# Constant-tile matmuls in five pauses of TensorE, in a two-layer hybrid diffusion step

## Chip, cores and metric

The kernel runs on one NeuronCore of a Trainium2 chip. The metric is the device time of one execution in microseconds (us), as the median of several runs. Times inside the kernel come from one profiled execution, counted from the start of its span. An fp32 matmul of the program leaves two records in the trace, one for each of its passes, so a row with x24 is 12 matmuls of the program.

## The reference

One inference step of a network with two layers, over 128 context tokens and 256 latent tokens of width 1024. What matters here:

```python
for l in range(DEPTH):                      # 2 layers
    m = split(silu(c) @ w_ada[l] + b_ada[l], 6)          # shift, scale, gate, twice
    h = rmsnorm(x, g_mix[l]) * (1 + m[1]) + m[0]
    op = even_mixer(h) if l % 2 == 0 else odd_mixer(h)   # conv + attention, or gated MLP
    x = x + m[2] * op
    h = rmsnorm(x, g_ffn[l]) * (1 + m[4]) + m[3]
    x = x + m[5] * moe(h)                                # 16 experts, best group, top 2 in it
y = rmsnorm(x, g_final)
```

`moe` scores every token for 16 experts (the router), takes the two best of the best group of four, and adds `w2[e] @ (silu(w1[e] @ h) * (w3[e] @ h))` of both, weighted.

## The kernel before

All tensors are fp32. Activations are held transposed, 128 channels by 384 tokens to a tile, eight tiles for the width. The program of each engine is written out by hand in one order, and semaphores tie the engines together. PSUM is eight banks, given out in a fixed order; `opened(key)` waits until the bank's earlier product was taken, `closed` counts a product as full. Weights come through a ring of slots in SBUF, filled from SyncE's queue in order as soon as the slot's last user is done.

The stretches that the change touches, in order of time:

- **Head.** `norm(0)` makes the mean of squares of the input: a matmul of `share[:, 0, :]` (a 128x128 tile that holds 1/1024 everywhere) with the sum of six squares (L1720, waits for `s_acc`), and one with the last square (L1722). `lead_row(0)` and `lead_turn(0)` make the first adaLN columns (L1667, L1674). Then `lead_ev` runs the first six columns of the even layer's input projection (L1765), one pair of input tiles at a time, as the normed tiles `hT` become ready (ACT L778, VectorE L1090). The remaining `lead_row(j)` stand between the pairs.
- **Router**, in `dispatch(l)`, once per layer. After the last shift products (`shifted(1)`, L1934, operands of 8 rows) TensorE waits for `s_mask`, the choice of experts that VectorE works out, and then counts the places (`slots`, L1964 to L1968). VectorE turns them into selection tiles, and `first_rows` (L1983) gathers the first pass's tokens by matmul with these tiles: 12 matmuls, then the table of places (L1991, L1999), then 12 more. GpSimd fetches the next passes' rows by that table (L653), and the passes over the experts begin (L2079 up, L2093 down).
- **Behind the passes**, in `moe(l)` and `moe_add(l)`, once per layer. TensorE waits until the last pass's sums were copied (`s_y0`, `s_y1`), reads a count (L2141) and skips a rare path (`experts_all`). `moe_add` opens the eight banks, multiplies the last pass's rows by their weights (L2148, 8 matmuls of 384 columns), and adds for each of three token tiles, when its sum of gathered rows is there (`s_sum`, from VectorE L1031), 8 matmuls with the identity (L2152). VectorE then adds the eight banks to the residual `xT` (L1031), and the next norm follows.

Of the kernel before, what the change touches and what calls it, by code (L numbers as in the profile page):

```python
# [18 lines left out]
P = 128  # L19
# [3 lines left out]
T = TP + TS  # L23
# [24 lines left out]
PASSES = PLACES // P  # L48
# [178 lines left out]
def build(nc, a, out):  # L227
    ctx = ExitStack()
    with ctx:
# [39 lines left out]
        share = sb("share", [P, 3, P])  # L269
# [148 lines left out]
        s_comb, s_mask, s_index, s_hstored = sem("combine_ready"), sem("mask_ready"), sem("index_ready"), sem("h_stored")  # L418
# [38 lines left out]
        def moe_bank(l, role):  # L457
            return bank[(role + role_of(l)) % BANKS]
# [1139 lines left out]
        def _(pe):  # L1598
            def opened(*key):

                n = PRODUCT_AT[key]
                if n >= BANKS:
                    emptied(PRODUCTS[n - BANKS])
                return bank[n % BANKS]
# [107 lines left out]

            sq_at = [0]

            def norm(q):
                if q in ADDED:
                    sq_n[0] += KD
                    ps = opened("norm", q)[:, 0:T]
                    pe.wait_ge(s_acc, (ADDED.index(q) + 1) * ADDS)
                    pe.matmul(ps, share[:, 0, :], acc[:, :], start=True, stop=False)  # L1720
                    pe.wait_ge(s_sq, sq_n[0])
                    closed(pe.matmul(ps, share[:, 0, :], sq[:, (KD - 1) % 4, :], start=False, stop=True), "norm", q)  # L1722
                else:
                    sq_at[0] = 0
                    mean_squares(("norm", q), KD, 0)
# [24 lines left out]
                transposed(("ev_in", n), weights(("ev_in", n // 6), 768), n % 6, hT)  # L1750

            lead_ps = [opened("ev_in", n) for n in range(6)]
            w = ring[:, HOME["ev_in", 0][0], :].rearrange("p (k n) -> p k n", n=768)

            def lead_ev(k, tiles):
# [41 lines left out]
            for t in range(NKEY // P):  # L1797
                ps = opened("v_up", t)
# [4 lines left out]
            for h in range(HEADS):  # L1803
                ps = opened("q_up", h)
# [3 lines left out]
            for j in range(HEADS // 2):  # L1808
                ps = opened("k_up", j)
# [96 lines left out]
            def dispatch(l):  # L1906
# [42 lines left out]
                ps = bank[bank_of(("norm", 2 * l + 1))[0]]  # L1949
# [7 lines left out]
                    tr = pe.transpose(ps_router[:, t * P:t * P + P], logit_t[:, t * P:t * P + P], ident[:, :])  # L1957
                tr.then_inc(s_logits, 1)
                shifted(1)
                pe.wait_ge(s_mask, l + 1)  # L1960
                pe.wait_ge(s_prefix, 3)
                ps = opened("slots", l)

                pe.matmul(ps[:, 0:NT * NE], earlier_b[:, :], top_b[:, :], start=True, stop=False)  # L1964
                for u in range(1, NT):
                    pe.matmul(ps[:, u * NE:NT * NE], ones_b[:, :], top_b[:, 0:(NT - u) * NE], start=False, stop=(u == NT - 1))
                for t in range(NT):
                    mm = pe.matmul(ps[:, NT * NE:NT * NE + NE], ones_b[:, :], top_b[:, t * NE:t * NE + NE],  # L1968
                                   start=(t == 0), stop=(t == NT - 1))
# [19 lines left out]
                ps = opened("table", l, 0)  # L1989
# [145 lines left out]
            def moe(l):  # L2135
                experts_routed(l)

                pe.wait_ge(s_y0, (l + 1) * PASSES)
                pe.wait_ge(s_y1, (l + 1) * PASSES)
                pe.wait_ge(s_most, l + 1)  # L2140
                excess = pe.value_load(most_i[0:1, l:l + 1], min_val=0, max_val=T)  # L2141
                with pe.If(excess > 0):
                    experts_all(l)

            def moe_add(l):
                sums = [opened("moe_t", l, d) for d in range(KD)]
                for d in range(KD):
                    pe.matmul(sums[d][:, 0:T], y_slot[:, (PASSES - 1) % 2, d * P:d * P + P], last_wT, start=True, stop=False)  # L2148
                for t in range(NT):
                    pe.wait_ge(s_sum, l * NT + t + 1)  # L2150
                    for d in range(KD):
                        mm = pe.matmul(sums[d][:, t * P:t * P + P], moe_out[:, t, d * P:d * P + P], ident[:, :],  # L2152
                                       start=False, stop=(t == NT - 1))
                        if t == NT - 1:
                            closed(mm, "moe_t", l, d)
# [132 lines left out]
```

## Time and profile before

| | us |
|---|---|
| median of 3 runs | 723.02 (720.43 to 723.14) |
| the profiled execution, whole | 724.06 |
| its span, from first to last instruction | 722.3 |
| TensorE busy in the span | 658.4 (91%) |
| VectorE busy | 313.7 (43%) |
| ScalarE busy | 163.3 (23%) |
| mean granted TensorE clock, as a share of the full one | 0.972 |

The chain of waits follows the work that ended last back to the start and names what each piece waited for. A timeline row gives start, length, engine, line, operation, tiles, count and in brackets the idle time of that engine before it with what ended it. A stretch of windows gives busy time per engine and the granted clock, where 1.00 is 2.4 GHz and 0.50 is 1.2 GHz.

### The profile page before, as it was taken

What the parts mean: (1) busy time and instruction counts of PE and PEld (TensorE: products, weight loads), DVE (VectorE), ACT (ScalarE), POOL (GpSimd) and SP (SyncE); (2) the same over time, 40 slices, a digit from 0 to 9 for tenths busy, and PEclk for the clock granted to TensorE, in tenths of its full rate; (3) what the DMA queues carried; (4) which work ended last, traced back from release to release, by engine and by line L of the source; (5) the groups of instructions that cost most, each with busy time, mean ns of one, the idle gap of its engine ahead of it and who ended that gap; (6) DMA issues with size and microseconds to landing.
All of it is one profiled execution on the core that took longest, in us unless ns stands there. A gap on an engine that the chain in (4) does not pass through costs nothing.

```text
span 722.3 us, 11245 instructions
## 1 busy us (share of the span) xinstructions
PE 658.4 (91%) x4579; PEld 345.2 (48%) x4579; DVE 313.7 (43%) x679; ACT 163.3 (23%) x337; POOL 51.0 (7%) x104
## 2 busy tenths in 40 slices
PE   3799999999989979999996999999997799999974
PEld 1465555557755544333332744556654543333242
DVE  3216668365536754221111537820676542311126
ACT  4112000244432241111111430221112411111123
POOL 2000000000000001111113000000000011111130
PEclk9999999999999979999999899999999899999998
DMA  9997354769994367999995893642934489999742
GB/s 315 362 395 303 162 213 165 302 265 424 419 434 189 139 254 279 343 415 417 421 429 205 325 401 121 244 181 110 431 142 179 200 294 353 421 420 419 330 162 87
DMA packets 38533, 210.75 MB, mean 292 GB/s; under 512 B 4849, under 2 KB 15889, under 8 KB 23120
## 3 DMA queue, kind: packets, MB, share of 16 engines
q1 hardware_dynamic: 27792, 182.07, 63.1%
q0 software_dynamic: 7376, 21.24, 8.0%
q10 hardware_dynamic: 3312, 6.70, 2.5%
q8 instruction: 38, 0.62, 0.3%
q14 instruction: 15, 0.12, 0.0%
HBM read 198.57 MB, written 17.45 MB: 299 GB/s over the span
## 4 chain that ended last, share of the span: by engine, by line
PE 70%; DVE 15%; DMA 8%; issue 4%; ACT 2%; POOL 0%; DVEq 0%; POOLq 0%; SPq 0%; ACTq 0%
PE bank L1738 16%; PE bank L2079 15%; PE bank L2093 8%; PE bank L1765 5%; DVE work L1031 5%; PE bank L2175 4%; DMA work<-in_ada_w 3%; DVE work L1028 3%; PE bank L1806 2%; PE bank L1983 2%; DMA work<-h_all,table 2%; DVE xT L1031 2%; DMA y_slots<-work,y_row 2%; DVE state L1028 1%; PE bank L2047 1%
## 5 line engine op out<-in xcount | busy, mean ns | idle before, releaser
L1738 PE MATMUL bank<-state,ring 128*128 128x384 f32 x320 | 104.8, 487 | 0.0
L2079 PE MATMUL bank<-ring,work 128*32 128x512 f32 x896 | 100.9, 594 | 0.0
L1738 PE MATMUL bank<-work,ring 128*128 128x384 f32 x256 | 86.1, 496 | 0.3 <-DVE work L1028 0.3
L1738 PEld LDWEIGHTS bank<-state,ring 128*128 128x128 f32 x320 | 60.2, 190 | 41.1 <-issue 0.8
L1738 PEld LDWEIGHTS bank<-work,ring 128*128 128x128 f32 x256 | 48.8, 193 | 34.8 <-issue 2.5
L2079 PEld LDWEIGHTS bank<-ring,work 128*32 128x32 f32 x896 | 28.5, 110 | 59.9 <-issue 59.6
L1508 DVE COPY work<-bank 128x512 f32<-128x512 f32 x16 | 11.1, 691 | 104.7 <-PE bank L2053 104.7
L2093 PE MATMUL bank<-ring,work 128*32 128x512 f32 x448 | 51.0, 595 | 2.3 <-ACT work L902 2.3
L1031 DVE SCALAR_TENSOR_TENSOR work<-ring,csil,work 128x768 f32<-128x768 f32 x56 | 52.5, 1012 | 0.0
L653 POOL DMA_INDIRECT work<-h_all,table x16 | 16.9, 1055 | 437.3 <-PE bank L1983 354.8
L2175 PE MATMUL bank<-ring,state 128*128 128x512 f32 x96 | 41.9, 594 | 2.4 <-ACT state L778 2.4
L733 ACT ACTIVATE state<-xT 128x384 f32<-128x384 f32 x40 | 20.2, 520 | 94.6 <-DVE xT L1031 90.6
L1765 PE MATMUL bank<-state,ring 128*128 128x384 f32 x96 | 34.0, 510 | 4.5 <-ACT state L778 4.5
L1534 DVE COPY work<-bank 128x512 f32<-128x512 f32 x18 | 12.4, 691 | 52.1 <-PE bank L2093 52.1
L1031 DVE SCALAR_TENSOR_TENSOR xT<-bank,mod,xT 128x128 f32<-128x128 f32 x64 | 22.4, 410 | 28.2 <-PE bank L1738 21.9
L2175 PEld LDWEIGHTS bank<-ring,state 128*128 128x128 f32 x96 | 18.0, 190 | 24.3 <-issue 22.8
L1028 DVE TENSOR_TENSOR mod<-bank,smalls 128x8 f32<-128x8 f32 (+1 forms) x31 | 3.8, 159 | 58.1 <-PE bank L1689 30.6
L2079 PE MATMUL bank<-work 128*32 128x512 f32 x160 | 28.9, 594 | 0.0
L2079 PE MATMUL bank<-state,work 128*32 128x512 f32 x96 | 28.9, 594 | 0.0
L2093 PEld LDWEIGHTS bank<-ring,work 128*32 128x32 f32 x448 | 13.3, 109 | 29.8 <-issue 26.6
L1765 PEld LDWEIGHTS bank<-state,ring 128*128 128x128 f32 x96 | 18.4, 198 | 17.6 <-DVE state L1090 4.6
L1031 DVE SCALAR_TENSOR_TENSOR work<-work,csil 128x768 f32<-128x768 f32 x28 | 26.7, 1012 | 0.1
(257 smaller groups left out, 808.1 us busy)
## 6 DMA issues: line engine op xcount, KB each, us to landing
ring<-in_moe SPq DMA_DIRECT2D x72, 1024.0 KB, 11.9
ring<-in_ada_w SPq DMA_DIRECT2D x10, 3072.0 KB, 15.0
work<-in_moe SPq DMA_DIRECT2D x12, 1024.0 KB, 9.8
state<-in_moe SPq DMA_DIRECT2D x12, 1024.0 KB, 10.7
ring<-in_ada_w SPq DMA_DIRECT2D x9, 1024.0 KB, 12.4
work<-in_ada_w SPq DMA_DIRECT2D x3, 3072.0 KB, 15.2
ring<-in_gm_in SPq DMA_DIRECT2D x4, 2048.0 KB, 7.9
ring<-in_ev_in SPq DMA_DIRECT2D x2, 3072.0 KB, 12.3
```

The lines of the kernel that those rows point to most:

```text
L653: pool.indirect_dma_start(h_slot[:, p % 2, :], None, h_all, bass.IndirectOffsetOnAxis(ap=table[:, l, p:p + 1], axis=0), bounds_check=T - 1 ...
L733: act.activation(sq[:, k % 4, :], xT[:, k, :], ACT.Square).then_inc(s_sq, 1)
L1028: return dve.tensor_tensor(o, x, y, op)
L1031: return dve.scalar_tensor_tensor(out=o, in0=x, scalar=s, in1=y, op0=op0, op1=op1)
L1534: dve.tensor_copy(y_slot[:, b, 512:D], moe_bank(l, 5)[:, :]).then_inc(s_y1, 1)
L1738: mm = pe.matmul(ps[:, 0:T], w[:, k, j * P:j * P + P], x[:, k, :], start=(k == 0), stop=(k == KD - 1))
L1765: mm = pe.matmul(lead_ps[n][:, 0:T], w[:, k, n * P:n * P + P], hT[:, k, :], start=(k == 0), stop=(k == KD - 1))
L1806: mm = pe.matmul(ps[:, 0:T], w_q[:, k, h * P:h * P + P], q_a[:, k, :], start=(k == 0), stop=(k == NQ - 1))
L1983: mm = pe.matmul(ps[:, k % 4 * P:k % 4 * P + P], h_rows[:, t, k * P:k * P + P], near[:, t, :], start=(t == 0), stop=(t == NT - 1))
L2079: mm = pe.matmul(moe_bank(l, p % 2)[rows, :], h_slotT[:, p % 2, k * P + BLOCK * n:k * P + BLOCK * n + BLOCK], held(place_of(e))[:, k * 512 ...
L2093: mm = pe.matmul(moe_bank(l, 4 + half)[rows, :], hiddenT[:, p % 2, c * P + BLOCK * n:c * P + BLOCK * n + BLOCK], held(place_of(e))[:, at_: ...
L2175: mm = pe.matmul(ps[:, :], hT[:, k, t * P:t * P + P], w[:, k, :], start=(k == 0), stop=(k == KD - 1))
```

## The change

`keep_busy(ps, tile, times)` multiplies a tile with itself `times` times into the first 128 columns of a bank; the products are never read. It is called with `share[:, 0, :]`: 22 times ahead of the first norm's wait, 13 times ahead of the first `lead_ev`, 13 times in each router between the shift products and the wait for the mask, and 6 times in each layer ahead of the wait for the last copies. In layer 0 alone, six more such matmuls accumulate into columns 384 to 511 of the first bank of `moe_add`, which nothing reads, between L2148 and the sums. In the router, the wait for the mask moves behind the wait for `s_prefix` and the opening of the bank. Each real product that follows in such a bank starts anew or lies in other columns.

```diff
+            def keep_busy(ps, tile, times):
+
+                for _ in range(times):
+                    pe.matmul(ps[:, 0:P], tile, tile, start=True, stop=True)
+
             def norm(q):
                 if q in ADDED:
                     sq_n[0] += KD
                     ps = opened("norm", q)[:, 0:T]
+                    if q == 0:
+                        keep_busy(ps, share[:, 0, :], 22)
                     pe.wait_ge(s_acc, (ADDED.index(q) + 1) * ADDS)
...
             lead_ps = [opened("ev_in", n) for n in range(6)]
+            keep_busy(lead_ps[0], share[:, 0, :], 13)
...
                 shifted(1)
-                pe.wait_ge(s_mask, l + 1)
                 pe.wait_ge(s_prefix, 3)
                 ps = opened("slots", l)
+                keep_busy(ps, share[:, 0, :], 13)
+                pe.wait_ge(s_mask, l + 1)
...
             def moe(l):
                 experts_routed(l)
 
+                keep_busy(moe_bank(l, 6 + (PASSES - 1) % 2), share[:, 0, :], 6)
                 pe.wait_ge(s_y0, (l + 1) * PASSES)
...
                     pe.matmul(sums[d][:, 0:T], y_slot[:, (PASSES - 1) % 2, d * P:d * P + P], last_wT, start=True, stop=False)
+                if l == 0:
+                    for _ in range(6):
+                        pe.matmul(sums[0][:, T:T + P], share[:, 0, :], share[:, 0, :], start=False, stop=False)
                 for t in range(NT):
```

TensorE's program at the head, before; in brackets are the semaphores that a row waits for:

```order
L1720 MATMUL bank<-state,share 128x384 [waits squares_added,constants_set]
L1722 MATMUL bank<-state,share 128x384 [waits square_ready]
L1667 MATMUL bank<-ring,csil 32x128 [waits lead_columns0,silu_c]
L1667 MATMUL bank<-ring,csil 32x128 x31
L1674 MATMUL bank<-smalls,ada_row 128x128 [waits lead_copied,consts_in]
L1765 MATMUL bank<-state,ring 128x384 [waits lead_ev_rows0,h_prompt,h_sample]
```

Here TensorE's first matmul waits for the squares, and the first of L1765 follows the turned columns (L1674) at once. The same place after (L1727, L1729 and L1773 are the former L1720, L1722 and L1765):

```order
L1718 MATMUL bank<-share 128x128 [waits constants_set]
L1718 MATMUL bank<-share 128x128 x21
L1727 MATMUL bank<-state,share 128x384 [waits squares_added]
L1729 MATMUL bank<-state,share 128x384 [waits square_ready]
L1667 MATMUL bank<-ring,csil 32x128 [waits lead_columns0,silu_c]
L1667 MATMUL bank<-ring,csil 32x128 x31
L1674 MATMUL bank<-smalls,ada_row 128x128 [waits lead_copied,consts_in]
L1718 MATMUL bank<-share 128x128 x13
L1773 MATMUL bank<-state,ring 128x384 [waits lead_ev_rows0,h_prompt,h_sample]
```

The 22 wait for the constants only, and the 13 for nothing. TensorE's program in layer 0's router before, with bank numbers:

```order
L1934 MATMUL bank3<-work,state 128x512
L1964 MATMUL bank5<-top_b,earlier_b 128x48 [waits bank_taken5,prefix_ready,mask_ready]
L1966 MATMUL bank5<-top_b,ones_b 128x32
L1966 MATMUL bank5<-top_b,ones_b 128x16
L1968 MATMUL bank5<-top_b,ones_b 128x16 x3
```

Here the first matmul of the count waits for bank, prefix and mask together. The same place after (L1942 is the former L1934, L1973 to L1977 the former L1964 to L1968):

```order
L1942 MATMUL bank3<-work,state 128x512
L1718 MATMUL bank5<-share 128x128 [waits bank_taken5,prefix_ready]
L1718 MATMUL bank5<-share 128x128 x12
L1973 MATMUL bank5<-top_b,earlier_b 128x48 [waits mask_ready]
L1975 MATMUL bank5<-top_b,ones_b 128x32
L1975 MATMUL bank5<-top_b,ones_b 128x16
L1977 MATMUL bank5<-top_b,ones_b 128x16 x3
```

The 13 stand in the queue ahead of the count of places, which alone waits for the mask.

## Rows read from the trace of the kernel before

**Rows 1.** Page: the chain that ended last, share of the span by engine.

```profile
PE 70%; DVE 15%; DMA 8%; issue 4%; ACT 2%; POOL 0%; DVEq 0%; POOLq 0%; SPq 0%; ACTq 0%
```

**Rows 2.** Chain of waits in order of time: start, length (us), what.

```profile
11.09 1.62 PE bank L1720 x2
12.71 1.29 PE bank L1722 x2
...
31.99 5.81 PE bank L1765 x18
...
207.19 12.62 DMA work<-in_ada_w
```

**Rows 3.** Timeline of TensorE in the head.

```profile
22.06 5.80 PE L1765 MATMUL bank<-state,ring 128*128 128x384 f32 x12 [4.46 <-ACT state L778]
```

**Rows 4.** Timeline of GpSimd in the head.

```profile
1.46 0.10 POOL L628 MEMSET no_token<- 128x1 f32 x1
```

**Rows 5.** Windows: stretch, length, busy (instructions) of PE, PEld, DVE, ACT, POOL; PEclk, DMA share, GB/s.

```profile
22.10:25.70 3.60, 3.60 (x6) 1.92 (x7) 0.10 (x1) 0.24 (x1) 0.00 (x0) 0.53 1.05 384
...
257.90:261.20 3.30, 2.77 (x18) 1.01 (x18) 1.49 (x8) 2.72 (x6) 0.00 (x0) 1.00 0.59 246
261.30:264.60 3.30, 0.04 (x1) 0.04 (x2) 2.92 (x13) 2.07 (x4) 0.00 (x0) 0.50 0.67 277
...
401.30:404.60 3.30, 3.30 (x18) 3.30 (x17) 1.28 (x1) 0.22 (x1) 0.00 (x0) 0.50 0.36 79
...
694.80:698.10 3.30, 3.30 (x7) 1.79 (x6) 1.38 (x2) 1.15 (x2) 0.00 (x0) 0.50 0.86 327
```

**Rows 6.** Timeline around the router of layer 0, all engines.

```profile
255.17 0.81 PE L1720 MATMUL bank<-state,share 128*128 128x384 f32 x2
...
264.56 0.22 PE L1964 MATMUL bank<-top_b,earlier_b 128*128 128x48 bf16 x1 [3.89 <-DVE top_b L1031]
...
266.13 5.46 PE L1983 MATMUL bank<-work 128*128 128x128 f32 x24 [0.71 <-DVE s_place L1404]
...
272.19 2.92 PE L1983 MATMUL bank<-work 128*128 128x128 f32 x24
272.37 0.16 DVE L1354 TENSOR_SCALAR table<-bank 128x3 uint32<-128x3 f32 x1 [3.01 <-PE bank L1999]
...
276.07 1.22 POOL L653 DMA_INDIRECT work<-h_all,table  x1 [171.48 <-PE bank L1983]
```

**Rows 7.** Timeline around the router of layer 1, TensorE.

```profile
570.80 0.22 PE L1964 MATMUL bank<-top_b,earlier_b 128*128 128x48 bf16 x1 [3.89 <-DVE top_b L1031]
...
572.38 4.31 PE L1983 MATMUL bank<-work 128*128 128x128 f32 x24 [0.71 <-DVE s_place L1404]
```

**Rows 8.** Timeline behind the passes of layer 0, TensorE and VectorE.

```profile
388.74 5.40 PE L2148 MATMUL bank<-work 128*128 128x384 f32 x16 [2.65 <-issue]
...
396.89 2.97 PE L2152 MATMUL bank<-smalls,state 128*128 128x128 f32 x16 [2.75 <-DVE state L1031]
...
400.53 5.78 PE L2152 MATMUL bank<-smalls,state 128*128 128x128 f32 x32 [0.67 <-DVE state L1031]
401.55 1.28 DVE L1031 SCALAR_TENSOR_TENSOR state<-state,weight 128x1024 f32<-128x1024 f32 x1 [1.08 <-ACT state L919]
...
404.77 5.29 DVE L1031 SCALAR_TENSOR_TENSOR xT<-bank,mod,xT 128x128 f32<-128x128 f32 x16 [1.94 <-PE bank L2152]
```

**Rows 9.** Timeline behind the passes of layer 1, TensorE and VectorE.

```profile
694.27 7.09 PE L2148 MATMUL bank<-work 128*128 128x384 f32 x16 [2.44 <-issue]
...
699.64 1.28 DVE L1031 SCALAR_TENSOR_TENSOR state<-state,weight 128x1024 f32<-128x1024 f32 x1 [2.03 <-DMA state<-y_slots,index]
...
705.19 5.29 DVE L1031 SCALAR_TENSOR_TENSOR xT<-bank,mod,xT 128x128 f32<-128x128 f32 x16 [4.26 <-PE bank L2152]
```

**Rows 10.** Timeline of SyncE's queue: the second load for `lead_row(1)`.

```profile
9.34 2.46 SPq L508 DMA_DIRECT2D ring<-in_ada_w  x1
```

**Rows 11.** DMA issues of that moment: KB each, us from issue to landing.

```profile
ring<-in_ada_w SPq DMA_DIRECT2D x1, 1024.0 KB, 14.8
```

## The prediction

> **What bounds the kernel now.** I began with the chain that ended last: TensorE holds 70% of it [rows 1], so a microsecond that TensorE loses in those stretches is one of the kernel. Then I looked for stretches in which the same instruction takes longer than elsewhere, and asked the windows for the granted clock there. Both agree. In the head, 12 records of L1765 take 5.80 us [rows 3], and a little later 18 of them take 5.81 [rows 2]; the clock stood at 0.53 in the first 3.6 us of the former [rows 5], that is almost wholly at 1.2 GHz. In the router of layer 0, the first 24 records of L1983 take 5.46 us and the next 24 of the same form 2.92 [rows 6]. Behind the passes of layer 0 the clock is 0.50 while L2152 runs, and in layer 1 while L2148 runs [rows 5]. Ahead of each such stretch TensorE had been idle: 4.46 us [rows 3], 3.89 in each router [rows 6, 7], 2.75 in layer 0 [rows 8], 2.44 in layer 1 [rows 9]. The change fills those pauses with work that nothing reads. So two prices decide: what the low clock costs on the chain, and whether the fillers end before what they stand in front of.
>
> **The price of a filler.** It has the form of L1983, so the rows give both ends: 2.92/12 = 0.243 us at the high clock, 5.46/12 = 0.455 us at the low one [rows 6].
>
> **Head, first call (22).** They need only constants, which GpSimd has set by about 1.6 us [rows 4]. At the low clock throughout they take 22 x 0.455 = 10.0 us and end at 11.6, half a microsecond past 11.09, where the norm's first matmul starts now [rows 2]; if the clock rises on the way, they end before it. The norm pair takes 1.62 + 1.29 = 2.91 us [rows 2]; its twin in the router, at the high clock, shows 0.81 where this one shows 1.62 [rows 6]. So half goes: **-1.45 us**, and VectorE's reciprocal and the normed tiles, which follow on the chain, start that much sooner. Ends: -1.45 and -0.95.
>
> **Head, second call (13).** At 0.243 us they take 3.16 of the 4.46 us pause. L1765's 12 records then take 12/18 of 5.81 = 3.87 us: **-1.93 us**. What comes late next could be a load. The second half of `lead_row(1)`'s columns is issued at 9.34 us and lands 14.8 later [rows 10, 11], at 24.1. TensorE would want it at 22.06 - 1.45 + 3.87 = 24.5, against 27.9 now. It fits with 0.4 us to spare, so I count the whole 3.38 us of the head.
>
> **Routers.** If the clock is high at L1983, its first batch takes 2.92 us: **-2.54 us** in layer 0 and 4.31 - 2.92 = **-1.39 us** in layer 1 [rows 6, 7]. VectorE stands idle for 3.01 us until the table product of that batch's end [rows 6], more than the gain, so it does not hold the batch back. The fetch of rows by that table, the order of the expert loads and the passes themselves all start from there (GpSimd's fetch at 276.07 waits for L1983 [rows 6]), so loads and passes move together. Against this stands the fillers' end: 13 x 0.243 = 3.16 us fit the 3.89 us pause, 13 x 0.455 = 5.92 us overrun it by 2.03 us. Queued behind them is the count of places; VectorE waits for that, and all the rest for VectorE. The clock was still high in 257.9 to 261.2 and low from 261.3 on [rows 5], 0.6 us after the pause began (264.56 - 3.89 = 260.67). If it falls there all the same, 2.4 fillers are through and the other 10.6 take up to 4.8 us, an end of 266.1, or 1.5 us late; back at the high clock partway, as in the head, where the 1.93 us lost are 3.9 us at half the rate, about 1.0 late. I take **+0.8 us** for both routers together, between 0 (the clock holds) and 4.1 (both wholly at the low clock).
>
> **Behind the passes, layer 0.** The six ahead of the waits take 1.46 us of a 2.65 us pause, the six behind L2148 as much of 2.75 us [rows 8]. A token tile's 8 matmuls of L2152 have the filler's form, 1.94 us at the high clock. The first tile starts at 396.89 and the second at 400.53, each as its sum comes. The second would end at 402.5; the third's sum is there at 401.55 + 1.28 = 402.83, so the first bank is full one matmul later, at 403.1. The residual, which now waits for TensorE until 404.77, moves by **-1.67 us**.
>
> **Behind the passes, layer 1.** L2148 takes 7.09 us here and 5.40 in layer 0 at the high clock [rows 8, 9]: **-1.69 us**. The last sum is there at 699.64 + 1.28 = 700.9, while TensorE would reach it after two token tiles at 694.27 + 5.40 + 2 x 1.94 = 703.6, so TensorE still ends last, and the residual at 705.19 moves with it. The read of the count (L2141) stands behind the fillers; should it wait until they are done, it starts at 691.83 + 1.46 = 693.3, later than the copies it waits for by at most 0.7 us. The pause of 2.44 us is longer than the fillers, so I take 0 and keep 0.7 for the range.
>
> **Sum.** 1.45 + 1.93 + 2.54 + 1.39 + 1.67 + 1.69 = 10.67 us gained, 0.8 given back: 9.87 off 724.06, the profiled execution's own time, or **714.2 us**. That execution lies 1.04 above the median of 723.02; where in a pause the clock falls seems to differ from run to run, and what the change takes away is just this part, so I set 714.2 against the median as it is.
>
> **Rivals.**
>
> *The clock falls in the routers all the same.* For it: TensorE was busy 2.77 of the 3.30 us ahead of the fall [rows 5], yet the clock fell; that work was shift products of 8 rows and transposes, so the pause may, for the clock, begin well before the fillers. Against it: they come without a gap behind that work. Each router then pays 2.03 us ahead of the count, and has its L1983 at the high clock: -0.5 and +0.6 us, nothing in sum. 724.06 - (1.45 + 1.93 + 1.67 + 1.69) + 0.1 = 717.4 us. Chance 0.22. (The Trainium skill, "TensorE: Matmul & The Clock Gate", Part 4 on transposes, says that the full clock does not engage for transposes, which do not count as busy work in the same way; by that rule this rival is what happens in part. The trace agrees so far that the clock fell behind such a stretch, but it does not part the transposes from the products of 8 rows.)
>
> *The loads take the head's gain.* `lead_row(1)` has 0.4 us to spare. If its columns land later, or a later load such as the one that stands for 12.62 us in the chain at 207.19 [rows 2] does not move up with the work ahead of it, the second term or all of the head is lost: 716.1 to 717.6 us. For it: a load is on the chain there. Against it: it is issued only when the attention's last product is full. Chance 0.10.
>
> *Slower: the fillers run at the low clock.* If a constant tile times itself does not count as work for the clock, all fillers cost 0.455 us. The 22 end 0.5 us late, the 13 behind `lead_turn` at 17.60 + 5.92 = 23.5 instead of 22.06, 1.45 late, each router 2.03 late, the sixes (2.73 us) 0.3 late in layer 1. The work behind stays as slow as now: 724.06 + 0.5 + 1.45 + 4.06 + 0.3 = 730.4 us. It decides from the point where 13 fillers outlast 3.89 us, 0.30 us each. Against it: in the rows the clock rises under matmuls of this very form. Chance 0.06.
>
> *It does not do what it says.* The fillers end 0.7 to 1.3 us before the pauses do, and the clock could fall behind them; then the time stays at 723. Against it: no gap of that length is followed by a fall in the rows above. Chance 0.05.
>
> **How the numbers follow.** The forecast has 0.57. Its low side: the 0.8 us do not arise (713.4), and three runs of the kernel before lie 2.7 us apart, of which I let 1.7 go below: 711.7. Its high side reaches to the first rival with the 0.7 us of the read of the count: 718.1. That leaves out the last two rivals, 0.11, and some of the ends. A measurement of this kernel can tell about 0.5%, or 3.6 us, from no change. Forecast and first two rivals are faster by more than that (0.89, of which I move 0.01 to no change), the last is the same, the third slower: 0.88, 0.06, 0.06.
>
> **What the profile after would show.** Right: the head's norm pair at about 1.5 us together, the first 12 records of L1773 near 3.9 us, a start of these near 20.6; fillers of 0.24 us in the routers that end before the mask's wait does; first batches of 2.9 us in both; a granted clock of 1.00 behind the passes, L2158 at 5.4 us in layer 1. Wrong: fillers of 0.45 us that end after the mask is there (first rival in the routers, third if everywhere); a wait of L1667 for a load near 24 us (second); a clock of 0.50 again under L1773 or L2158 (fourth). A low clock at a place that the change leaves alone would move the time by about a microsecond and a half either way and say nothing of the steps.

## The result: half of what was forecast

The changed kernel takes 719.0 us (median of 20 runs, 716.2 to 721.75), the kernel before, in runs beside it, 724.06 (20 runs, 719.84 to 726.6): a ratio of 0.9934, 95% interval 0.9918 to 0.995. It is faster by 5.1 us, where 9.9 were forecast, and ends above the range's high end of 718.1. A second series gave 0.9922 (0.9892 to 0.9952). The profiled execution took 717.68 us, its span is 715.5.

Lines have moved: the norm pair's L1720 and L1722 are now L1727 and L1729, L1765 is L1773, L1964 is L1973, L1983 is L1992, L2148 is L2158, L2152 is L2165, L2175 is L2188, L2079 is L2088. The fillers are L1718 and L2161; each shows as two records.

The chain that ended last, by engine, from the page of the profile after, to set against [rows 1]:

```profile
PE 69%; DVE 14%; DMA 10%; issue 4%; ACT 2%; SPq 1%; POOL 0%; DVEq 0%; POOLq 0%; ACTq 0%
```

TensorE still holds it; two points have gone to loads. One load is about as long as these two points: it brings the columns of `lead_row(1)`, and the chain of waits after runs through it in the head (start, length, what):

```profile
9.11 15.86 DMA ring<-in_ada_w
```

The timeline of TensorE in the head of the kernel after (start, length, what, idle time before and what ended it):

```profile
1.61 7.76 PE L1718 MATMUL bank<-share 128*128 128x128 f32 x44 [1.61 <-POOL no_token L628]
10.92 0.91 PE L1727 MATMUL bank<-state,share 128*128 128x384 f32 x2 [1.55 <-DVE state L1028]
11.67 0.81 PE L1729 MATMUL bank<-state,share 128*128 128x384 f32 x2
...
20.55 4.11 PE L1773 MATMUL bank<-state,ring 128*128 128x384 f32 x12 [0.85 <-DVE state L1090]
25.00 1.95 PE L1667 MATMUL bank<-ring,csil 128*32 128x128 f32 x64 [0.34 <-DMA ring<-in_ada_w]
```

Against [rows 2, 3] the norm pair, from its first start to its last end, is down from 2.91 to 1.56 us (its two rows overlap by 0.16), the 12 records are down from 5.80 to 4.11, and `lead_row(1)` waits 0.34 us for its columns. The same timeline at the routers, and behind the passes with VectorE's residual, to set against [rows 6 to 9]:

```profile
258.47 3.17 PE L1718 MATMUL bank<-share 128*128 128x128 f32 x26
262.42 0.20 PE L1973 MATMUL bank<-top_b,earlier_b 128*128 128x48 bf16 x1 [0.78 <-DVE top_b L1031]
...
263.96 2.92 PE L1992 MATMUL bank<-work 128*128 128x128 f32 x24 [0.96 <-DVE s_place L1404]
...
383.90 5.40 PE L2158 MATMUL bank<-work 128*128 128x384 f32 x16 [1.01 <-issue]
...
391.64 2.05 PE L2165 MATMUL bank<-smalls,state 128*128 128x128 f32 x16 [1.01 <-DVE state L1031]
...
397.68 5.29 DVE L1031 SCALAR_TENSOR_TENSOR xT<-bank,mod,xT 128x128 f32<-128x128 f32 x16 [0.58 <-PE bank L2165]
...
566.91 2.92 PE L1992 MATMUL bank<-work 128*128 128x128 f32 x24 [0.96 <-DVE s_place L1404]
...
689.24 5.40 PE L2158 MATMUL bank<-work 128*128 128x384 f32 x16 [0.82 <-issue]
...
698.47 5.29 DVE L1031 SCALAR_TENSOR_TENSOR xT<-bank,mod,xT 128x128 f32<-128x128 f32 x16 [1.89 <-PE bank L2165]
```

Every filled place looks nearly as forecast here: first batches of 2.92 us in both routers, L2158 at 5.40 in both layers. Windows of the kernel after (columns as in [rows 5]) show a clock of 1.00 under the head's L1773, under layer 0's L2165 and under layer 1's L2158, and 0.50 at two other places:

```profile
20.50:24.10 3.60, 3.55 (x11) 2.20 (x12) 0.20 (x1) 0.34 (x1) 0.00 (x0) 1.00 1.10 377
...
391.60:395.00 3.40, 2.10 (x17) 1.91 (x17) 1.29 (x1) 1.51 (x2) 0.00 (x0) 1.00 0.87 337
...
689.20:692.60 3.40, 3.36 (x11) 2.05 (x12) 1.99 (x2) 1.15 (x1) 0.08 (x1) 1.00 0.93 353
...
409.80:413.20 3.40, 3.40 (x5) 1.34 (x6) 3.40 (x10) 2.11 (x5) 0.00 (x0) 0.50 0.97 414
...
583.90:587.30 3.40, 3.40 (x20) 1.02 (x24) 1.76 (x7) 1.43 (x2) 0.99 (x1) 0.50 0.75 282
```

In the last two the clock is at 0.50, that is 1.2 GHz. They lie behind two pauses that the change leaves alone: the wait for the normed tiles of `norm(2)`, the first norm of layer 1 (L2188; an expectation below calls it the second norm of layer 0), and the wait for the first fetch of rows in layer 1 (L2056):

```profile
409.65 2.74 PE L2188 MATMUL bank<-ring,state 128*128 128x512 f32 x3 [2.37 <-ACT state L778]
...
582.36 0.66 PE L2056 MATMUL bank<-smalls,work 128*128 128x128 f32 x4 [2.03 <-DMA work<-h_all,table]
...
583.86 5.33 PE L2088 MATMUL bank<-ring,work 128*32 128x512 f32 x32
```

In the kernel before (timeline) the same 48 records of L2175 took 20.84 us behind the same pause of 2.37; here they take 22.53. The 32 of L2079 took 3.64 there:

```profile
416.74 20.84 PE L2175 MATMUL bank<-ring,state 128*128 128x512 f32 x48 [2.37 <-ACT state L778]
...
590.50 3.64 PE L2079 MATMUL bank<-ring,work 128*32 128x512 f32 x32
```

So 3.4 us are lost that were not lost in the profile of before. A third place is odd: in the middle of one group of the attention TensorE waits 0.93 us with no semaphore to wait for, and another group of the same line takes 1.50 us instead of 1.06:

```profile
185.50 0.61 PE L1681 MATMUL bank<-ring,csil 128*32 128x128 f32 x15
187.05 0.73 PE L1681 MATMUL bank<-ring,csil 128*32 128x128 f32 x17 [0.93 <-issue]
```

**Where the time went, by stretches.** One profile is one draw, so both kernels were profiled again: before three times, after four. The program was cut at the same ten instructions in each; the table has the length of each stretch in us, up to the start of the instruction named.

| stretch, up to (line of before) | before, 3 profiles | after, 4 profiles | difference of means | forecast |
|---|---|---|---|---|
| head, second L1667 | 27.79, 28.94, 28.93 | 25.00, 25.30, 24.94, 24.89 | **-3.52** | -3.38 |
| projections, attention, first L1738 behind it | 179.30, 179.30, 179.31 | 181.00, 180.82, 179.32, 182.18 | +1.53 | 0 |
| output projection, up to L1631 | 38.79, 39.07, 38.92 | 37.75, 37.42, 39.00, 37.44 | -1.02 | 0 |
| router of layer 0, L1999 | 26.16, 26.55, 26.51 | 23.55, 25.19, 24.22, 24.19 | **-2.12** | -2.54, less a share of the 0.8 |
| passes and their end, L1707 | 134.18, 132.84, 134.03 | 131.83, 131.51, 133.04, 132.09 | **-1.57** | -1.67 |
| gated MLP of layer 1 behind `norm(2)`, L1689 | 31.20, 32.84, 30.85 | 32.90, 32.95, 32.90, 32.95 | +1.30 | 0 |
| rest of that gated MLP, L1917 | 120.77, 120.98, 121.67 | 120.73, 121.39, 121.92, 121.92 | +0.35 | 0 |
| router of layer 1, L1999 | 18.93, 18.89, 18.92 | 17.50, 17.50, 17.51, 17.50 | **-1.41** | -1.39, less a share of the 0.8 |
| first fetch and pass, L2115 | 16.95, 15.75, 16.90 | 18.87, 18.70, 18.73, 18.86 | +2.26 | 0 |
| rest of the passes, L2152 at the end | 107.13, 105.42, 107.19 | 105.35, 105.43, 105.38, 105.36 | **-1.20** | -1.69 |

The five stretches that hold a fill give 3.52 + 2.12 + 1.57 + 1.41 + 1.20 = 9.82 us; the forecast was 9.87. The five between give back 1.53 - 1.02 + 1.30 + 0.35 + 2.26 = 4.42. What is left, 5.40, is near the 5.1 us of the medians; behind the last cut come 21.1 us in all seven.

A stretch is longer than the place that was filled in it. The passes and their end last 132 us, and in kernels with nothing filled there (below) they are about as short as in the change's 131.51 to 133.04: 131.42 to 133.16 in three profiles of router_only, 131.89 in code_only, 132.25 in head_only. So it isn't shown that the 1.57 us come from the fill.

### The profile page after: what moved, and what is told of

Same layout as the page of the kernel before. It is cut to its first block, busy times and chain, and to the rows that moved or that the text cites. A ratio compares the mean times of both kernels' runs of the same rounds, so it can differ in the third digit from the quotient of the medians.

```text
span 715.5 us, 11560 instructions
## 1 busy us (share of the span) xinstructions
PE 671.4 (94%) x4737; PEld 356.9 (50%) x4737; DVE 313.6 (44%) x679; ACT 163.6 (23%) x337; POOL 50.0 (7%) x104
## 4 chain that ended last, share of the span: by engine, by line
PE 69%; DVE 14%; DMA 10%; issue 4%; ACT 2%; SPq 1%; POOL 0%; DVEq 0%; POOLq 0%; ACTq 0%
PE bank L1745 16%; PE bank L2088 15%; PE bank L2102 9%; DVE work L1031 5%; PE bank L2188 4%; PE bank L1773 4%; DMA work<-in_ada_w 3%; DVE work L1028 3%; DMA ring<-in_ada_w 2%; PE bank L1814 2%; DMA work<-h_all,table 2%; DVE xT L1031 2%; DMA y_slots<-work,y_row 2%; PE bank L1992 2%; PE bank L2056 1%
## 5 line engine op out<-in xcount | busy, mean ns | idle before, releaser
L1745 PE MATMUL bank<-state,ring 128*128 128x384 f32 x320 | 104.8, 487 | 0.0
L2088 PE MATMUL bank<-ring,work 128*32 128x512 f32 x896 | 102.6, 602 | 0.0
L1745 PE MATMUL bank<-work,ring 128*128 128x384 f32 x256 | 86.1, 496 | 0.3 <-DVE work L1028 0.3
L1745 PEld LDWEIGHTS bank<-state,ring 128*128 128x128 f32 x320 | 60.2, 190 | 41.1 <-issue 0.8
L1745 PEld LDWEIGHTS bank<-work,ring 128*128 128x128 f32 x256 | 48.8, 193 | 34.9 <-issue 2.5
L2088 PEld LDWEIGHTS bank<-ring,work 128*32 128x32 f32 x896 | 28.5, 111 | 61.7 <-issue 61.3
L2102 PE MATMUL bank<-ring,work 128*32 128x512 f32 x448 | 51.0, 595 | 2.2 <-ACT work L902 2.2
L2188 PE MATMUL bank<-ring,state 128*128 128x512 f32 x96 | 43.6, 613 | 2.4 <-ACT state L778 2.4
L1773 PE MATMUL bank<-state,ring 128*128 128x384 f32 x96 | 32.3, 490 | 0.8 <-DVE state L1090 0.8
L2188 PEld LDWEIGHTS bank<-ring,state 128*128 128x128 f32 x96 | 18.6, 196 | 25.4 <-issue 23.9
L2088 PE MATMUL bank<-work 128*32 128x512 f32 x160 | 28.9, 594 | 0.0
L2088 PE MATMUL bank<-state,work 128*32 128x512 f32 x96 | 28.9, 594 | 0.0
L910 ACT ACTIVATE work<-bank 128x512 f32<-128x512 f32 x18 | 10.8, 597 | 63.9 <-PE bank L2102 63.9
```

The source lines that it names most:

```text
L1745: mm = pe.matmul(ps[:, 0:T], w[:, k, j * P:j * P + P], x[:, k, :], start=(k == 0), stop=(k == KD - 1))
L1773: mm = pe.matmul(lead_ps[n][:, 0:T], w[:, k, n * P:n * P + P], hT[:, k, :], start=(k == 0), stop=(k == KD - 1))
L2088: mm = pe.matmul(moe_bank(l, p % 2)[rows, :], h_slotT[:, p % 2, k * P + BLOCK * n:k * P + BLOCK * n + BLOCK], held(place_of(e))[:, k * 512 ...
L2102: mm = pe.matmul(moe_bank(l, 4 + half)[rows, :], hiddenT[:, p % 2, c * P + BLOCK * n:c * P + BLOCK * n + BLOCK], held(place_of(e))[:, at_: ...
L2188: mm = pe.matmul(ps[:, :], hT[:, k, t * P:t * P + P], w[:, k, :], start=(k == 0), stop=(k == KD - 1))
```

## The experiments

Theories. **C, the next pause:** what a filled pause saves is lost in pauses left alone, because the low clock turns up there. **A, chance:** the low clock falls at many places, differently in each run, and the filled ones are only some of them. **B, loads:** work that moves earlier waits for loads that don't. **D, code:** the added instructions shift the program, and the waits for no semaphore are the price.

**One part at a time.** Three kernels keep one part of the change:

```diff
 head_only:   keeps the 22 and the 13 of the head
 router_only: keeps the 13 ahead of the wait for s_mask
 end_only:    keeps the 6 ahead of the count and the 6 of layer 0
```

> Only the 22 and the 13 fillers of the head. Theory A (the gains arise where they were predicted, and what is missing are low-clock stretches in pauses that the change leaves alone, which come and go from run to run): the head keeps its 2.8 us up to the start of the attention, the time falls by 1.5 to 3 us. Theory B (the work that is moved up runs into loads and code fetches of TensorE, which stand where they stood): less than 1 us is left of it by the end of the attention.

> Only the 13 fillers in each router. Theory A: first batches of L1983 at 2.9 us in both layers, and 3 to 4 us off the whole time. Theory B: as the passes' loads move with the router, the same here; the two do not part in this run. If the fillers run at the low clock (first rival of the prediction): batches at 2.9 us but the count of places up to 2 us late, and no change of the time.

> Only the fillers behind the passes. Theory A: 1.7 us in each layer where the run before had its low clock there, and nothing where it had not, so 1 to 3 us off the median. Theory B: the same, as nothing but VectorE stands behind these matmuls.

Measured: the head alone 0.993 (0.9907 to 0.9954), 718.81 us; the routers alone 0.9994 (0.9968 to 1.002), 723.05; the ends alone 0.998 (0.9957 to 1.0003), 722.74. Of 724.16 us that is 5.1, 0.4 and 1.4 us, where the terms were 3.4, 3.1 and 3.4. The head's fill alone gives as much as the whole change; the other two are not clear of no change. For the routers this isn't settled: two later single runs of router_only took 716.47 and 719.09 us, where the kernel before beside them took 725.62 and 725.42. In its three profiles the 13 fillers last 4.80 us instead of 3.17 in five routers of six and end late, so the routers' stretches are shorter by 1.2 to 2.2 and by 0.8 us, not by the forecast 2.5 and 1.4. In the first of them some of this is lost again at the first fetch of layer 1, where the pause is 3.16 us, the low clock follows, and the stretch takes 20.00 us against 16.53 in the mean before:

```profile
583.50 0.66 PE L2053 MATMUL bank<-smalls,work 128*128 128x128 f32 x4 [3.16 <-DMA work<-h_all,table]
```

**The same kernels profiled again.** These profiles are in the table. In before_2 the low clock was also behind `norm(2)` and not behind the last passes, the reverse of the first profile.

> The changed kernel once more, for a second profile. Theory A: the low clock behind norm(2), behind the weighed columns and behind the first fetch (1.7 us each) does not stand in the same set of places as in the first profile; the five filled places stay near what they were. If instead the same three fall again, the change itself sets them (theory C: time gained in one pause is taken back in the next).

> The kernel before once more, for a second profile. Theory A: of the pauses that the change leaves alone, another number falls than the one (ahead of layer 1's last mixing product) of the first profile. Theory C: again only that one.

> The changed kernel a third time, for a third profile. Theory A: again another set of low-clock stretches in the pauses that the change leaves alone, one to three of them, and the five filled places at the high clock in most. Theory D: a wait without a semaphore of 0 to 1.5 us at L1681 of the attention.

> The kernel before a third time, for a third profile. Theory A: one to three low-clock stretches in the pauses that the change leaves alone. Theory D: no wait without a semaphore at L1681 of the attention.

after_2 took 719.09 us and after_3 721.0, before_2 723.43 and before_3 726.1. What the routers' fillers meet differs: the clock held in the first profile; in after_2 it fell behind them, and the first batch took 4.54 us; in after_3 it fell under them (4.80 us instead of 3.17), as in after_4 (below).

**Code alone.** The kernel before with 35 products of one column in the head's two places:

```diff
+            def one_column(ps, times):
...
+                    pe.matmul(ps[:, 0:1], share[:, 0, :], share[:, 0, 0:1], start=True, stop=True)
...
+                        one_column(ps, 22)
...
+            one_column(lead_ps[0], 13)
```

> The kernel before, with the head's 35 fillers as products of one column: the instructions without the time. Theory D: the head starts as late and as slow as before, and the attention loses 0 to 3 us at L1681 by waits with no semaphore; the median 0.5 to 2 us above before. If those waits come from work that is moved up: none here, and the time of before within 0.5 us.

Measured 0.9979 (0.9956 to 1.0002), 723.15 us. These products filled the pauses too, 9.55 us for the 22 and 2.96 for the 13, and the clock did not rise: the norm pair's rows show 1.63 and 1.49 us, the 12 records 5.57. So it isn't mere filling of the pause that makes the head faster. Its attention has no wait without a semaphore, and it isn't slower: for the head's code theory D falls as an explanation of the missing half; the code added elsewhere was not tested. Such waits did come in four kernels, all with filled heads: the change (0.93 us in the first profile, 0.60 and 0.30 in after_4, none in the other two), and turning (1.49), filled_more (0.66) and all_wide (1.35 and 3.46) below. Why is open.

**Turning instead of multiplying.** In the routers and ahead of the count the fillers become transposes of the same tile:

```diff
+                    pe.transpose(ps[:, 0:P], share[:, 0, :], ident[:, :])
...
-                keep_busy(ps, share[:, 0, :], 13)
+                keep_turning(ps, 13)
```

> The change, but the fillers of the routers and those ahead of the count are transposes of the constant tile (with the identity as the other operand) in place of products. If transposes do not hold the clock: low-clock stretches at the first batches of L1983 again in both layers, 4.3 to 5.5 us, and 2 to 4 us more than the change. If they hold it as products do: the change's time within 1 us.

Measured 0.9943 (0.9914 to 0.9972), 719.63 us, within a microsecond of the change. The profile (721.52 us) in its router of layer 0, timeline and then windows:

```profile
259.62 1.65 PE L1723 MATMUL bank<-smalls,share 128*128 128x128 f32 x13
...
265.11 4.36 PE L1997 MATMUL bank<-work 128*128 128x128 f32 x24 [0.96 <-DVE s_place L1404]
```

```profile
261.30:264.60 3.30, 0.58 (x8) 0.34 (x8) 2.76 (x12) 1.59 (x3) 0.00 (x0) 1.00 0.88 360
264.80:268.00 3.20, 2.89 (x13) 2.92 (x14) 2.95 (x15) 0.00 (x0) 0.00 (x0) 0.50 0.23 93
```

Thirteen transposes last 1.65 us and leave 2.31 of the pause. The clock was high until they and the pause were over, then low, and the first batch took 4.36 us instead of 2.92; in layer 1 it took 4.46. The time stayed that of the change all the same, where 2 to 4 us more were expected. The Trainium skill ("TensorE: Matmul & The Clock Gate", Part 4) says that transposes don't count as busy work in the same way. The low clock behind them agrees with that; but they also filled less of the pause, so the run doesn't part the two causes.

**More pauses filled.** all_filled is the change with 13 fillers ahead of the weighed rows that come before each router (L1631), 7 behind `norm(2)` and 4 ahead of the wait for the first fetch:

```diff
+                ps = opened("ada_row", n)
+                if n in HEAD_ADA:
+                    keep_busy(ps, share[:, 0, :], 13)
                 pe.wait_ge(s_weighed, 2 * KD * (WEIGHED.index(n) + 1))
...
+                        keep_busy(moe_bank(l, 2), share[:, 0, :], 4)
+                    pe.wait_ge(s_h[b], 16 * (l * len(range(2 - b, PASSES, 2)) + (p + 1) // 2))
...
+                    if c == 0 and t == 0:
+                        keep_busy(ps, share[:, 0, :], 7)
```

filled_more has 15 in the routers and 3 ahead of the first rows besides. all_wide is all_filled with fillers of 384 columns, a third as many; those at the first fetch and behind layer 0's L2158 stay as they are.

> The change, and fillers in three more pauses of each layer or of one: 13 ahead of the head row's wait for the weighed columns (L1631), 7 ahead of the first matmul behind norm(2), 4 ahead of the wait for the first fetched rows (L2047). Theory A: the low-clock stretches that the changed kernel shows there (three, of 1.7 us each) are gone, a mean clock over 0.99, and 3 to 5 us less than the change alone, so 8 to 10 us less than before. Theory B: within 1 us of the change alone, 5 us less than before.

> As all_filled, with 15 fillers in place of 13 in the routers and 3 more between the count of places and the first batch of L1983, where all_filled still showed a fall in both layers (batches of 4.5 us). Theory A: batches of 2.9 us in both layers and a further 1 to 3 us less than all_filled, 711 to 713 us. If the fillers overrun the mask or the selection tiles: no gain over all_filled.

> As all_filled, but a filler multiplies the tile with 384 columns in place of 128, a third as many of them (7 and 5 in the head, 5 in the routers and ahead of the weighed columns, 2 ahead of the count, 3 behind norm(2)); the same time is filled with a third of the instructions. Theory D (the waits of up to 1.5 us in the attention's L1681 that end with no semaphore are TensorE's wait for its own code, at a place in the program that the head's extra instructions move into the densest stretch): no such wait, and 1 to 2 us less than all_filled, 712 to 714 us. If the waits come from the weights' loads: they stay, and so does the time of all_filled.

Measured: all_filled 0.9873 (0.9847 to 0.99), 714.26 us; filled_more 0.9879 (0.984 to 0.9917), 717.0; all_wide 0.9934 (0.9904 to 0.9964), 719.85. all_filled has the gain that was forecast for the change. filled_more, of which 711 to 713 us were expected, shows no further gain: in its profile the 15 fillers of layer 0 last 5.24 us, where 15 at 0.243 make 3.65, and end late. all_wide has the change's gain only; why is open. Its profile (723.59 us) has 3.46 us without a semaphore within one group behind the passes:

```profile
688.89 1.21 PE L2166 MATMUL bank<-work 128*128 128x384 f32 x3 [0.91 <-issue]
693.56 6.68 PE L2166 MATMUL bank<-work 128*128 128x384 f32 x11 [3.46 <-issue]
```

**The two pauses alone.** next_filled is the change with only the last two pieces of the diff above (7 and 4); pauses_only has these two without the change; router_only_2 is router_only again, for its profile.

> The change with seven more fillers behind the second norm of layer 0 (ahead of the first matmul that needs the normed tiles) and four ahead of the wait for the first fetch of rows, in both layers; nothing ahead of the weighed rows in the head. If the missing half of the forecast was given back in these two pauses, which the change leaves alone, the profiles of the change put that at 1.3 us behind the norm and 2.2 behind the fetch of layer 1 against the kernel before: 719.0 less 3.5, so 715.5 us. If it was given back by chance, at whatever place the low clock happens to fall, two pauses out of many hold it back for a small part: 718 us or more. If it is lost ahead of the router (attention, loads), the time stays at 719.

> The kernel before with only the two fills of the run beside it (seven behind the norm, four ahead of the first fetch, both layers), none of the change's own. If a pause loses its microseconds on its own account, this takes from before what the three profiles of before show lost there: the low clock behind the norm in one of three (0.6 us in the mean) and none behind the fetch, so 723.5 us. If what is taken from one pause turns up in the next one, the gain is nothing or the pauses behind the passes lose it: 724 us, with the low clock behind the passes in both layers.

> The routers' fillers alone, once more, for its profile: does the low clock stand again behind the first fetch of layer 1? It did there in all four profiles of kernels with fillers in both routers and nothing filled behind the fetch, and in none of six of kernels without. If the fill of the router brings it there: again, 5.3 us for the first 32 products of the pass instead of 3.6. If those four were chance: no.

Measured: next_filled 0.9859 (0.9811 to 0.9907), 716.72 us; pauses_only 0.9949 (0.9921 to 0.9978), 721.25, both against 725.62; router_only_2 716.47. So filling these two pauses on top of the change brings back the size of the missing half. But it gives about 3.7 us on the kernel before too, where its three profiles show only 0.5 us lost there, so C as a law (what one place saves the next loses) isn't what the times say: the two gains add up, 0.9934 x 0.9949 = 0.988. And router_only_2 shows filled routers with no low clock behind the first fetch, its pause 1.08 us. next_filled's own four fillers there were too few (timeline of TensorE):

```profile
578.36 1.16 PE L1718 MATMUL bank<-share 128*128 128x128 f32 x8
581.64 0.66 PE L2057 MATMUL bank<-smalls,work 128*128 128x128 f32 x4 [2.12 <-DMA work<-h_all,table]
...
583.14 5.34 PE L2089 MATMUL bank<-ring,work 128*32 128x512 f32 x32
```

**That pause filled to its end.** next_longer, with the change and router_only once more on the same chip:

```diff
-                        keep_busy(moe_bank(l, 2), share[:, 0, :], 4)
+                        keep_busy(moe_bank(l, 2), share[:, 0, :], 10 if l else 4)
```

> next_filled with ten fillers instead of four ahead of the wait for the first fetch in layer 1. In next_filled's profile the four ended 2.1 us before the rows were there, and the clock stood low behind them all the same. If the length of what is left of that pause decides, ten (2.4 us) leave under 1 us of it, the first 32 products of the pass take 3.6 us instead of 5.3, and the kernel gains up to 1.7 us on next_filled: 0.983 to 0.986 of the kernel before, some 713 us. If the fillers move the fall to the next place, it stays at 0.986.

> The changed kernel once more on the same chip and against the same runs of the kernel before, so that next_longer can be set against it: 0.993 of the kernel before, with the first 32 products behind the first fetch of layer 1 at 5.3 us where the pause ahead of them is 2 us or longer, and at 3.6 where the rows come sooner.

> The routers' fillers alone, a third profile: the pause behind the first fetch of layer 1 was 3.2 us in the first, with the low clock behind it, and 1.1 us in the second, with none. If the length of that pause decides and not the fill of the router, a pause of under 1.8 us again goes with 3.6 us for the 32 products, one over 1.9 with 5.3.

Measured: next_longer 0.9873 (0.9841 to 0.9904), 715.38 us (712.06 to 717.37); the change 0.9922 (0.9892 to 0.9952), 719.27 (716.74 to 721.74); router_only_3 719.09. The two fills take 3.9 us off the change on one chip. The stretches put only part of this into the filled places. In the profiles of next_filled and next_longer the stretch behind `norm(2)` is 1.9 us shorter than in the change, and the one with the first fetch 1.3 longer and 1.4 shorter; the largest difference, 3.6 us, is in the rest of the gated MLP (117.94 and 117.91 us), where neither kernel fills anything. Next_longer is no better than next_filled in time, though its profile, of its fastest run, shows both places at the high clock (timeline):

```profile
410.20 20.87 PE L2191 MATMUL bank<-ring,state 128*128 128x512 f32 x48 [0.41 <-DVE state L1090]
...
543.55 5.43 PE L1745 MATMUL bank<-work,ring 128*128 128x384 f32 x16
...
576.42 2.50 PE L1718 MATMUL bank<-share 128*128 128x128 f32 x20
578.75 0.60 PE L2057 MATMUL bank<-smalls,work 128*128 128x128 f32 x4
...
580.20 3.64 PE L2089 MATMUL bank<-ring,work 128*32 128x512 f32 x32
```

router_only_3 shows that the length of the pause alone doesn't decide: 2.63 us, and the 32 records behind it took 3.64:

```profile
585.83 0.66 PE L2053 MATMUL bank<-smalls,work 128*128 128x128 f32 x4 [2.63 <-DMA work<-h_all,table]
...
587.33 3.64 PE L2085 MATMUL bank<-ring,work 128*32 128x512 f32 x32
```

In the other 15 profiles that have a wait left there, the clock goes with its length: nine waits of 0.59 to 1.80 us, all with 3.64 us behind them, and six of 1.89 to 3.16, all with 4.95 to 5.34.

And in after_4 the clock fell at two more places than in the first profile of the same kernel: in the last group of the attention, whose 16 records take 1.73 us at the high clock, and under the fillers of the router of layer 0, 4.64 us instead of 3.17, so that the count came without a gap behind them, late (timeline of TensorE):

```profile
204.14 3.00 PE L1863 MATMUL bank<-work 128*64 128x128 f32 x16 [0.92 <-DVE work L1227]
...
259.35 4.64 PE L1718 MATMUL bank<-share 128*128 128x128 f32 x26
263.83 0.19 PE L1973 MATMUL bank<-top_b,earlier_b 128*128 128x48 bf16 x1
...
265.36 2.92 PE L1992 MATMUL bank<-work 128*128 128x128 f32 x24 [0.96 <-DVE s_place L1404]
```

all_filled, next_filled and next_longer all beat the change; between them the intervals tell no difference.

## Why the prediction was right and wrong

**The prices of the five places held in sum, in part by luck.** The sum was 9.87, and the five stretches came out at 9.82. By term: the head 3.38, measured 3.52; the routers 2.54 + 1.39 - 0.8 = 3.13, measured 3.53; behind the passes 1.67 and 1.69, measured 1.57 and 1.20. The last is smaller because the kernel before pays it in two of three profiles only: its stretch was 105.42 us once, as short as in the changed kernel. That of layer 0 is not shown to be the fill's, as said above, and in end_only the fill failed: with it in place, the 48 records of layer 0's L2152 took 7.25 us, those of layer 1, at the high clock, 5.52. Within the head, the first profiles have the norm pair end 1.5 us sooner, as priced, the 12 records gain 1.7 instead of 1.93, and the wait for the load take 0.34; the stretch is 2.8 us shorter there, and 3.5 in the mean only because the kernel before was slower in its other two profiles. The 0.8 us set aside for fillers at the low clock was of the right kind: in two of four profiles they ended late in the router of layer 0.

**The step that failed** is the one from this sum to the time: "what the change takes away is just this part, so I set 714.2 against the median as it is", and with it the sentence that a low clock at a place left alone "would move the time by about a microsecond and a half either way and say nothing of the steps". The part taken away was near enough, but the rest didn't stay as it was: the five stretches between, put at nothing, grew by 4.42 us, 3.56 of them behind `norm(2)` and at the first fetch. The prediction read each low stretch as a property of its pause, from one profile, and took every pause without one as free. The profiles show that `norm(2)`'s pause of 2.1 to 2.4 us is followed by the low clock in one of three profiles of before and in four of four of after; the first fetch of layer 1 in none of three and four of four; the last group of the attention in none and in two of four. These cost some 1.7, 1.3 to 1.7 and 1.3 to 1.5 us each time, and no rival had them: a rival "the low clock turns up in a pause left alone", priced at two pauses of 1.7, would have given 714.2 + 3.4 = 717.6, still 1.4 us short.

**Rivals.** *The clock falls in the routers all the same* happened in layer 0 in three of four profiles, once behind the fillers, twice under them, and cost less than priced: the stretch was still 1.2 to 2.2 us shorter than the mean before. *The loads take the head's gain* happened at 0.34 us, the wait at 25.00; as the chain now runs through that load, a still faster norm would likely gain nothing there unless the columns came sooner (nothing was run on this). The wait at L1631 took in most of what the attention lost (-1.02 of +1.53). *Slower* didn't happen. *It does not do what it says* didn't happen as a whole, but its reason did once: in after_2 the pause of 0.80 us behind the fillers of layer 0, and the one of 0.96 behind it, were followed by the low clock.

**What stays open.** The table shows where the missing half was lost, and filling the two pauses takes as much off, 3.9 us on one chip. That it comes back in those two places isn't shown, since the largest part of it lies in the gated MLP. Why the low clock is behind the two pauses in all four profiles of the change and rarely in those of before is not. That it is taken over from the filled place was the obvious reading, and pauses_only speaks against it, as the two fills are worth as much without the change, more than that kernel's profiles explain. Part of that can come from the gated MLP, too: its rest takes 119.36 us in the profile of pauses_only against 120.77 to 121.67 before. Chance by run (A) is part of it, since the same kernel's profiles differ by up to 3 us in a stretch, but four of four against none of three at the first fetch is hardly chance alone. There the wait for the rows is 1.89 to 2.15 us in the four profiles of the change and 0.59 to 1.80 in the three of before; router_only_3 shows that a longer wait needn't end in the low clock. Nothing was run that delays the rows by themselves.

## What to carry to other kernels

Where the low clock is the loss, profile the kernel more than once before pricing a fill, and put the pauses beside it into the sum: one profile shows which pauses it fell behind that time, not which ones it can fall behind. Afterwards cut both kernels into stretches at the same instructions, since a profile in which every changed place looks as forecast doesn't show where the time is lost again. In this kernel the change brought half of its price, as much as its two fills in the head did alone, and further fills brought the rest, in part at places that nobody filled. So measure fills one group at a time, by the time of the whole kernel.

## What was unexpected of the hardware

A fill can go with another clock far from itself. With `norm(2)`'s pause filled on top of the change, the 16 records of L1745 behind the weighed rows of layer 1, 133 us later, took 5.43 us (the row of next_longer above; next_filled has the same) instead of the 7.1 to 7.6 of all seven profiles of before and after, though neither kernel touches anything in between; in pauses_only they took 6.7. But end_only, which fills nothing at `norm(2)`, has 5.43 too. What goes with it is the pause just ahead, for the weighed rows (timelines of after and of next_longer):

```profile
545.01 0.64 PE L1631 MATMUL bank<-work 128*32 128x128 f32 x16 [3.99 <-DVE work L1031]
...
542.76 0.65 PE L1631 MATMUL bank<-work 128*32 128x128 f32 x16 [2.85 <-DVE work L1031]
```

VectorE weighs these rows as soon as their load is there (in before it had been idle for 5 us, and starts 0.1 us behind the landing). In the ten profiles of before, after, head_only, code_only and turning the load lands 13.0 to 13.4 us after its issue, the pause is 3.9 to 4.2 us and the records take 7.1 to 7.6. In the seven of router_only, end_only, pauses_only, next_filled and next_longer it lands after 11.8 to 12.1 us, the pause is 2.7 to 2.9 and they take 5.4 to 6.7. The shorter pause and the higher clock together are the 3.6 us by which next_filled and next_longer are shorter in this stretch. Why the load lands sooner there is open.

TensorE can also stop in the middle of a group with no semaphore to wait for, 0.3 to 3.5 us, seen only in kernels with filled heads and not in each of their profiles.
